# Adding the residual in an accumulating transfer, with later ready times in the order planner

## Chip, cores and metric

The kernel runs on 8 cores of one Trainium2 chip. Every core executes the same program on its own two sequences of 2048 tokens, without talking to the others. The metric is the device time of the slowest core in microseconds (us); lower is better.

## What is computed

A two-layer encoder trunk. Each layer is a token mixer and a gated MLP, and each of the four has a norm in front of it and one behind it ("sandwich"). The reference, cut to what matters here:

```
for i in range(DEPTH):                       # DEPTH = 2
    hn = _rmsnorm(h, g_pre_mix)
    mix = _windowed_gqa(hn, ...) if i == 0 else _short_conv_mixer(hn, ...)
    h = h + _rmsnorm(mix, g_post_mix)        # residual add
    f = _conv_glu_ffn(_rmsnorm(h, g_pre_ffn), ...)
    h = h + _rmsnorm(f, g_post_ffn)          # residual add
```

With 1024 channels, 16 heads of 64, windows of 128 tokens to each side, 2816 hidden units, and float32 inputs and output. There are four residual adds for each token.

## The kernel before, in words

Activations are kept transposed: 128 channels on the partitions, tokens along the free dimension. The 1024 channels are 8 chunks (`NCH`). The 4096 tokens of a core are 8 tiles of 512. Tiles 0, 2, 4, 6 go through stream 0 and tiles 1, 3, 5, 7 through stream 1; the two streams have their own tile `x` (float32, 8 chunks), weight ring (5 slots) and 3 PSUM banks each, and their work is interleaved on the engines so that one can compute while the other is between two stages. Two more banks serve side work: norm, q, k, v and attention of the tiles to come (`a_norm`, `a_kv`, `a_q`, `a_att`), which is spread over the streams' stages by `hook` and `spread`.

A tile passes four sections: attention output (`wo`), MLP of layer 0, short convolution, MLP of layer 1. Each ends in `down`: for each of 8 output chunks m, 8 or 22 matmuls into one bank; ScalarE squares it (`sq`) and writes the scaled value into `x`; a matmul with ones (`ps<-sq,ones`) sums the squares over the channels. Then ScalarE makes the factor `rs`, and for each chunk c VectorE multiplies `x` by `rs`, VectorE adds the residual, and the result is stored to `hd` in DRAM (or to `yT` behind the last section). The residual comes by a transfer from `hd` (from `xT` in `wo`) into one of the four buffers that `gs` and `gc` have in a stream, so the loads of chunks 4 to 7 start only when the adds of chunks 0 to 3 have let the buffers go. The next section begins with `pre_norm`: ScalarE squares the 8 chunks of `x` (`sq<-x_`), ones-matmuls sum them, `rs` again, and VectorE writes the normalised chunks in bf16, on which the matmuls of the section work. I call the stretch from `rs` of `down` to the first matmul of the next section a handover.

From layer 1 of tile 0 on the flag `late[0]` is set, and the loads of the residual and the stores are issued by GpSimd (POOL) instead of SyncE (SP); the weights stay with SP. In the last tile there are two sub-tiles (258 and 254 tokens), so the program has 36 passes through the adding loop of `down`, 288 chunks. 31 passes are built with `late[0]` set.

The order of instructions on each engine is written by a list scheduler when the program is built (`Graph.schedule`). It takes each operation at the time when it holds it to be ready, smallest due time `vt` first. It charges 0.55 us for the issue of a transfer on POOL, bytes/300e3 us for moving it (one transfer behind the other, all queues together), and 2.0 us till it has landed; `LAT` 0.1 us from engine to engine and `LAT_PE` 0.6 us from TensorE. On the chip each engine then runs its list in order, whatever the real times are: an instruction whose input is late holds all behind it.

Of the kernel before, what the change touches and what calls it, by code (L numbers as in the profile page):

```python
# [15 lines left out]
NCH = 8  # L16
# [51 lines left out]

class Op:
    __slots__ = ("eng", "fn", "dur", "vt", "preds", "dsem", "nbytes", "tab", "idx",  # L70
                 "succ", "left", "ready", "tok", "know", "pen")

    def __init__(self, eng, fn, dur, vt, dsem, nbytes, tab, pen):
        self.pen = pen
# [73 lines left out]
class Graph:  # L148
    TABLE_LOAD = 1.3
    LAT = 0.1  # L150
    LAT_PE = 0.6

    def __init__(self, engs):
        self.ops = []
        self.engs = engs
        self.vt = 0.0

    def op(self, eng, fn, dur, reads=(), writes=(), dsem=None, nbytes=0, tab=None, after=(), pen=3.0):
        o = Op(eng, fn, dur, self.vt, dsem, nbytes, tab, pen)
        o.idx = len(self.ops)  # L160
        p = o.preds
        for b in reads:
            if b.w is not None:
                p.add(b.w)
            if b.excl:
                for t in b.r:
                    if t.eng is not eng:
                        p.add(t)
        for b in writes:
            p.update(b.r)  # L170
            if b.w is not None:
                p.add(b.w)
        p.update(after)
        if dsem is not None:
            if dsem.prev is not None:
                p.add(dsem.prev)
            dsem.prev = o
        for b in reads:
            b.r.append(o)
        for b in writes:  # L180
            b.w = o
            b.r = []
        p.discard(o)
        self.ops.append(o)
        return o

    def schedule(self):
        for o in self.ops:
            o.succ = []
            o.left = len(o.preds)  # L190
            o.ready = 0.0
        for o in self.ops:
            for q in sorted(o.preds, key=lambda q: q.idx):
                q.succ.append(o)
        for e in self.engs:
            e.now = {}
            e.later = []
            e.free = 0.0
        for o in self.ops:
            if o.left == 0:  # L200
                push(o.eng.later, (0.0, o.vt, o.idx, o))
        dma_free = 0.0
        table = None
        order = []
        n = len(self.ops)
        while len(order) < n:
            best = None
            for e in self.engs:
                if not e.later and not any(e.now.values()):
                    continue  # L210
                while e.later and e.later[0][0] <= e.free:
                    _, v, i, o = pop(e.later)
                    push(e.now.setdefault(o.tab, []), (v, i, o))
                st = e.free if any(e.now.values()) else e.later[0][0]
                if best is None or st < best[0]:
                    best = (st, e)
            st, e = best
            while e.later and e.later[0][0] <= st:
                _, v, i, o = pop(e.later)
                push(e.now.setdefault(o.tab, []), (v, i, o))  # L220
            pick = None
            for tab, hp in e.now.items():
                if not hp:
                    continue
                key = hp[0][0] + (hp[0][2].pen if tab is not None and tab != table else 0.0)
                if pick is None or key < pick[0]:
                    pick = (key, tab)
            tab = pick[1]
            _, _, o = pop(e.now[tab])
            if tab is not None and tab != table:  # L230
                table = tab
                st += self.TABLE_LOAD
            e.free = st + o.dur
            if o.dsem is not None:
                dma_free = max(dma_free, e.free) + o.nbytes / 300e3
                fin = dma_free + 2.0
            else:
                fin = e.free
            order.append(o)
            for q in o.succ:  # L240
                if q.eng is e:
                    lat = fin if e.is_pe else fin + self.LAT
                else:
                    lat = fin + (self.LAT_PE if q.eng.is_pe else self.LAT)
                if lat > q.ready:
                    q.ready = lat
                q.left -= 1
                if q.left == 0:
                    push(q.eng.later, (q.ready, q.vt, q.idx, q))
        return order  # L250
# [46 lines left out]
def t_dve(n, rate=1):  # L297
    return (151 + n / rate) / 960.0
# [36 lines left out]

def f_memset(ap, v):
    return lambda e: e.memset(ap, v)


def f_dma(out, in_):  # L340
# [25 lines left out]
def build_program():  # L366
# [27 lines left out]
    with contextlib.ExitStack() as es:  # L394
# [8 lines left out]
        g = Graph(engs)  # L403
# [3 lines left out]
        def dsem(n):  # L407
            d = DSem(sem(n))
            all_dsems.append(d)
            return d  # L410
# [8 lines left out]
        class Stream:  # L419
            def __init__(self, i):  # L420
                self.i = i
                self.x = sb(f"x{i}_", [128, NCH, XW], F32)
                self.xbf = self.x[:, :, :].bitcast(BF16)
                self.act = sb(f"act{i}_", [128, NFF, XW], BF16)
                self.gs = ring(f"gs{i}_", 2, [128, XW], F32, True)
                self.yc = ring(f"gc{i}_", 2, [128, 512], F32, True)
                self.hl = Ring([self.gs.items[0], self.yc.items[0], self.gs.items[1], self.yc.items[1]])
                self.w = ring(f"w{i}_", 5, [128, 1024], BF16, True)
                self.sq = ring(f"sq{i}_", 2, [128, 512], BF16)
                self.rs = ring(f"rs{i}_", 1, [128, 512], F32)  # L430
                self.xB = [[Buf() for _ in range(2)] for _ in range(NCH)]
                self.actB = [[Buf() for _ in range(2)] for _ in range(NFF)]
                self.frontB = [Buf() for _ in range(2)]
                self.st = [[dsem(f"d_st{i}_{c}_{p}") for p in range(2)] for c in range(NCH)]
                self.st2 = [[dsem(f"d_su{i}_{c}_{p}") for p in range(2)] for c in range(NCH)]
                self.after = ()
                for k, it in enumerate(self.hl.items):
                    it.sw = dsem(f"d_hs{i}_{k}")
# [370 lines left out]
                tap(2, 0, na)  # L809
            return y  # L810

        def down(st, subs, ph_lag, l, gj, nk, wsrc, movs, res, dst):

            info = []
            for sub in subs:
# [2 lines left out]
            for m in range(NCH):  # L818
# [10 lines left out]
                for bk, (sub, a0, n, ss) in zip(bks, info):  # L829
                    c0 = sub.col  # L830
                    xc = st.xcells(m, c0, c0 + n)
                    sq = st.sq.next()
                    op(ACT, f_act(sq.ap[:, 0:n], bk.ap[:, 0:n], AF.Square), t_act(n), [bk.buf], [sq.buf])
                    op(ACT, f_act(st.x[:, m, c0:c0 + n], bk.ap[:, 0:n], AF.Copy, scale=gcol(l, gj, m)),
                       t_act(n, True), [bk.buf, cstB], xc)
                    st.pool.put(bk)
                    mm(ss.ap[:, 0:n], ones[:, :], sq.ap[:, 0:n], m == 0, m == NCH - 1, [sq.buf, constB], ss.buf, n)
            for si, (sub, a0, n, ss) in enumerate(info):
                c0 = sub.col
                rs = st.rs.next()  # L840
                rstd(ss, n, rs)
                st.pool.put(ss)
                for c in range(NCH):
                    hl = st.hl.next()
                    for (dst_ap, src_ap, nb, rb) in res(c, a0, n, hl.ap):
                        dma(dst_ap, src_ap, nb, rb, [hl.buf, hl.edge], hl.dsem, hl.sw, st.after)
# [2 lines left out]
                    op(DVE, f_tt(xv, xv, rs.ap[:, 0:n], ALU.mult), t_dve(n), xc + [rs.buf], xc)  # L849
                    op(DVE, f_tt(xv, xv, hl.ap[:, 0:n], ALU.add), t_dve(n), xc + [hl.buf, hl.edge], xc)  # L850
                    for (dst_ap, src_ap, nb, wb) in dst(c, a0, n, xv):
                        dma(dst_ap, src_ap, nb, xc, wb, st.st[c][si], st.st2[c][si])

        def split_seq(a0, n):
            if a0 < S < a0 + n:
# [24 lines left out]
        def ffn(st, t, subs, l):  # L880
# [7 lines left out]
            for j in range(NFF):  # L888
                sg = load_w(st.w, ("gu", l, 2 * j), bgu[l, 2 * j], wgu[l, 2 * j], 1024)
                su = load_w(st.w, ("gu", l, 2 * j + 1), bgu[l, 2 * j + 1], wgu[l, 2 * j + 1], 1024)  # L890
                for ge in ges:
# [15 lines left out]
            yield from down(st, subs, lag + 1, l, 3, NFF,  # L907
                            lambda m, k0, kn: (("d", l, m, k0), bd[l, m, :, k0 * 128:(k0 + kn) * 128],
                                               wd[l, m, :, k0 * 128:(k0 + kn) * 128]), from_act(st),
                            res_h, dst_h if l == 0 else dst_y)  # L910

        def conv_layer(st, t, subs):
            ph, lag = 1, LAG[1]
# [51 lines left out]
                late[0] = True  # L965
                yield from ffn(st, t, subs, 1)

        def spread(fn, v0, span):
            i0 = len(g.ops)
            keep = g.vt  # L970
            fn()
            n = len(g.ops) - i0
            for i in range(n):
                g.ops[i0 + i].vt = v0 + span * i / max(1, n)
            g.vt = keep
# [18 lines left out]
        def hook(t, what, l):  # L994
            if t >= 6:
                return
            if what == "wo" and t % 2 == 0:
                spread(lambda: side_qkv1(t + 2), g.vt, 160.0)
            elif what == "conv" and t % 2 == 0:
                spread(lambda: side_qkv2(t + 2), g.vt, 150.0)  # L1000
            elif what == "gu" and t % 2 == 1:
                last = silus[t, l]
                spread(lambda: a_att(t + 1 + l, s_pool, o_pool, [last]), g.vt, 130.0 if l == 0 else 76.0)

        rope_tables()

# [148 lines left out]
```

How the kernel before makes its waits and increments, by code:

```python
def replay(eng, e):  # L281
    for it in eng.seq:
        if it[0] == "w":
            e.wait_ge(it[1], it[2])
        else:
            it[1](e).then_inc(it[2], it[3])
```

## Time and profile before

| what | value |
|---|---|
| time, median of 3 runs | 3417.72 us (3417.7 to 3425.12) |
| time of the profiled execution | 3423.03 us |
| span of its slowest core (core 1) | 3421.5 us |
| spans of the 8 cores | 3369.0 to 3421.5 us |
| granted TensorE clock of core 1, mean | 0.956 of full speed |
| TensorE (PE) busy | 3069.8 us, 90% of the span |
| VectorE (DVE) busy | 1872.1 us, 55% |
| ScalarE (ACT) busy | 1911.8 us, 56% |
| GpSimd (POOL) busy | 423.0 us, 12% |
| moved by the DMA engines | 606.75 MB |

Busy times of the engines overlap, so they don't add up to the span. The engine whose busy share is near one is the one to look at; what the others do matters where it waits for them. The granted clock says at which share of full speed the chip let TensorE run.

### The profile page before, as it was taken

What the parts mean: (1) busy time and instruction counts of PE and PEld (TensorE: products, weight loads), DVE (VectorE), ACT (ScalarE), POOL (GpSimd) and SP (SyncE); (2) the same over time, 40 slices, a digit from 0 to 9 for tenths busy, and PEclk for the clock granted to TensorE, in tenths of its full rate; (3) what the DMA queues carried; (4) which work ended last, traced back from release to release, by engine and by line L of the source; (5) the groups of instructions that cost most, each with busy time, mean ns of one, the idle gap of its engine ahead of it and who ended that gap; (6) DMA issues with size and microseconds to landing.
All of it is one profiled execution on the core that took longest, in us unless ns stands there. A gap on an engine that the chain in (4) does not pass through costs nothing.

```text
span 3421.5 us, 52625 instructions; the slowest of 8 cores (3369.0 to 3421.5 us)
## 1 busy us (share of the span) xinstructions
PE 3069.8 (90%) x14792; PEld 1426.0 (42%) x14792; DVE 1872.1 (55%) x3590; ACT 1911.8 (56%) x3653; POOL 423.0 (12%) x795
## 2 busy tenths in 40 slices
PE   4788899888999899999899989999899989989895
PEld 1223343333433344434343334433343356655564
DVE  5455643556535563456643775466663666355752
ACT  2667645455447654555646764555545775345652
POOL 1000010111211110011101110111001110121102
PEclk9789999999999999999999999999999999999997
DMA  7467898989986766556655665555556555555554
GB/s 173 107 173 175 212 214 220 209 205 218 212 214 183 205 176 177 156 154 189 194 165 161 193 197 165 169 157 170 153 154 170 175 158 160 180 168 169 164 166 134
DMA packets 306361, 606.75 MB, mean 177 GB/s; under 512 B 39586, under 2 KB 62114, under 8 KB 306082
## 3 DMA queue, kind: packets, MB, share of 16 engines
q1 hardware_dynamic: 237410, 422.97, 41.9%
q0 software_dynamic: 68672, 180.43, 22.9%
q8 instruction: 130, 2.13, 0.3%
q14 instruction: 149, 1.22, 0.1%
HBM read 535.35 MB, written 116.13 MB: 190 GB/s over the span
## 4 chain that ended last, share of the span: by engine, by line
PE 70%; DMA 17%; issue 4%; ACT 4%; DVE 3%; POOL 1%; SPq 0%; DVEq 0%; ACTq 0%; POOLq 0%
PE ps L306 70%; DMA xs<-xT 4%; DMA gs<-hd 3%; DMA w<-bgu 2%; DVE x_ L319 2%; DMA gs<-xT 1%; DMA w<-wgu 1%; DMA yT<-x_ 1%; DMA w<-win 1%; ACT rs L315 1%; DMA gc<-hd 1%; POOL hd L341 1%; DMA wq<-wqk 1%; ACT rec L315 1%; DMA bgu<-w 0%
## 5 line engine op out<-in xcount | busy, mean ns | idle before, releaser
L306 PE MATMUL ps<-x_,w 128*128 128x512 bf16 (+7 forms) x8064 | 1690.0, 361 | 78.7 <-DVE act_ L319 23.0
L306 PEld LDWEIGHTS ps<-x_,w 128*128 128x128 bf16 x8064 | 787.5, 99 | 876.7 <-issue 168.8
L306 PE MATMUL ps<-act_,w 128*128 128x512 bf16 (+6 forms) x3744 | 819.2, 357 | 8.8 <-DMA w<-wd 5.7
L329 DVE SCALAR_TENSOR_TENSOR gc<-gs,cst_sb,gc 128x512 f32<-128x512 f32 (+10 forms) x1018 | 656.9, 653 | 181.1 <-ACT gc L315 134.0
L306 PEld LDWEIGHTS ps<-act_,w 128*128 128x128 bf16 x3744 | 357.7, 98 | 364.3 <-issue 46.8
L315 ACT ACTIVATE gs<-ps 128x512 f32<-128x512 f32 (+4 forms) x396 | 214.5, 546 | 374.1 <-PE ps L306 372.4
L315 ACT ACTIVATE gc<-gs,cst_sb 128x512 f32<-128x512 f32 (+6 forms) x468 | 312.0, 672 | 114.2 <-DVE gs L319 80.9
L319 DVE TENSOR_TENSOR act_<-act_,ps 128x512 bf16<-128x512 bf16 (+5 forms) x396 | 245.8, 627 | 184.0 <-ACT act_ L315 87.2
L315 ACT ACTIVATE act_<-gc 128x512 bf16<-128x512 f32 (+5 forms) x396 | 227.4, 578 | 160.8 <-DVE gc L329 147.0
L315 ACT ACTIVATE pt<-ps 128x512 bf16<-128x512 f32 x368 | 216.5, 595 | 123.5 <-PE ps L306 120.0
L315 ACT ACTIVATE sq<-ps 128x512 bf16<-128x512 f32 (+8 forms) x288 | 157.7, 548 | 200.7 <-PE ps L306 198.9
L306 PE MATMUL ps<-sq,ones 128*128 128x512 bf16 (+7 forms) x504 | 185.4, 375 | 80.3 <-ACT gs L315 43.8
L333 DVE COPY hs<-gs 128x2 f32<-128x2 f32 x416 | 69.2, 168 | 313.4 <-ACT gs L315 306.7
L306 PE MATMUL ps<-hns,wq 128*128 128x512 bf16 x640 | 186.3, 411 | 51.3 <-DVE hns L329 21.0
L319 DVE TENSOR_TENSOR x_<-x_,rs 128x512 f32<-128x512 f32 (+8 forms) x288 | 168.9, 627 | 83.7 <-ACT rs L315 82.0
L341 POOL DMA_DIRECT2D hd<-x_ x176 | 95.5, 543 | 835.4 <-DVE x_ L319 785.2
L315 ACT ACTIVATE x_<-ps,cst_sb 128x512 f32<-128x512 f32 (+8 forms) x288 | 182.9, 636 | 17.0 <-DMA yT<-x_ 14.7
L315 ACT ACTIVATE sq<-x_ 128x512 bf16<-128x512 f32 (+6 forms) x216 | 122.7, 580 | 124.3 <-DVE x_ L319 107.9
L315 ACT ACT_TABLE_LOAD x115 | 147.5, 1283 | 40.5 <-PE ps L306 14.5
L306 PE MATMUL ps<-q,k 64*128 64x512 bf16 x368 | 144.6, 400 | 15.7 <-ACT pt L315 15.2
L319 DVE TENSOR_TENSOR q<-ps,rec 64x512 bf16<-64x512 f32 x128 | 87.5, 683 | 119.1 <-ACT rec L315 80.7
L306 PE MATMUL ps<-q,w 128*128 128x512 bf16 (+2 forms) x576 | 141.1, 369 | 11.4 <-ACT x_ L315 10.6
(81 smaller groups left out, 2115.4 us busy)
## 6 DMA issues: line engine op xcount, KB each, us to landing
w<-bgu SPq DMA_DIRECT2D x616, 256.0 KB, 3.0
w<-bd SPq DMA_DIRECT2D x224, 256.0 KB, 3.0
w<-bin SPq DMA_DIRECT2D x168, 256.0 KB, 2.8
hd<-x_ POOLq DMA_DIRECT2D x128, 256.0 KB, 5.8
w<-wgu POOLq DMA_DIRECT2D x88, 256.0 KB, 6.8
bgu<-w SPq DMA_DIRECT2D x88, 256.0 KB, 5.7
w<-bd SPq DMA_DIRECT2D x112, 192.0 KB, 2.8
wq<-bqk SPq DMA_DIRECT2D x70, 256.0 KB, 3.5
```

Of the source, the lines that this page charges most:

```text
L306: return lambda e: e.matmul(out, lhsT=lhsT, rhs=rhs, start=start, stop=stop)
L315: return lambda e: e.activation(out=out, in_=in_, func=func, **kw)
L319: return lambda e: e.tensor_tensor(out=out, in0=in0, in1=in1, op=o)
L329: return lambda e: e.scalar_tensor_tensor(out=out, in0=in0, scalar=scalar, in1=in1, op0=o0, op1=o1)
L333: return lambda e: e.tensor_copy(out=out, in_=in_)
L341: return lambda e: e.dma_start(out=out, in_=in_)
```

## The change

Two things are changed together. First, in each pass of `down` built with `late[0]` set, save those behind layer 1's MLP of tiles 6 and 7 (`tail`), VectorE's add is gone: behind the multiplication GpSimd issues a transfer from DRAM that adds into `x` where it lies (`accum_op=ALU.add`), and the store of the chunk follows it. The residual needs no `gs` or `gc` buffer there. These are 28 passes, 224 chunks. Second, the planner holds operations to be ready later: 1.5 us more behind any transfer (`LAT_DMA`), 1.5 us more for the ones-matmuls of `down` save the last, and 2.5 us more for each step of the side work on q, k and v that takes its input from another engine.

```
     LAT_PE = 0.6
+    LAT_DMA = 1.5
...
+        o.slack = self.slack
...
-                    lat = fin + (self.LAT_PE if q.eng.is_pe else self.LAT)
+                    lat = fin + (self.LAT_PE if q.eng.is_pe else self.LAT) + q.slack
+                if o.dsem is not None:
+                    lat += self.LAT_DMA
...
+def f_dma_add(out, in_):
+    return lambda e: e.dma_start(out=out, in_=in_, accum_op=ALU.add)
...
-                self.st2 = [[dsem(f"d_su{i}_{c}_{p}") for p in range(2)] for c in range(NCH)]
+                self.st2 = [dsem(f"d_su{i}_{c}") for c in range(NCH)]
+                self.ac = [dsem(f"d_ac{i}_{c}") for c in range(NCH)]
...
-        def down(st, subs, ph_lag, l, gj, nk, wsrc, movs, res, dst):
+        def down(st, subs, ph_lag, l, gj, nk, wsrc, movs, res, dst, tail=False):
...
+                    g.slack = 1.5 if m < NCH - 1 else 0.0
                     mm(ss.ap[:, 0:n], ones[:, :], sq.ap[:, 0:n], m == 0, m == NCH - 1, [sq.buf, constB], ss.buf, n)
+                    g.slack = 0.0
...
                 for c in range(NCH):
+                    if late[0] and not tail:
+                        xv = st.x[:, c, c0:c0 + n]
+                        xc = st.xcells(c, c0, c0 + n)
+                        op(DVE, f_tt(xv, xv, rs.ap[:, 0:n], ALU.mult), t_dve(n), xc + [rs.buf], xc)
+                        for (dst_ap, src_ap, nb, rb) in res(c, a0, n, xv):
+                            op(POOL, f_dma_add(dst_ap, src_ap), 0.55, rb, xc, dsem=st.ac[c], nbytes=nb)
+                        for (dst_ap, src_ap, nb, wb) in dst(c, a0, n, xv):
+                            dma(dst_ap, src_ap, nb, xc, wb, st.st[c][si], st.st2[c])
+                        continue
...
-                            res_h, dst_h if l == 0 else dst_y)
+                            res_h, dst_h if l == 0 else dst_y, l == 1 and t >= 6)
...
-        def spread(fn, v0, span):
+        def spread(fn, v0, span, slack=0.0):
...
-                spread(lambda: side_qkv1(t + 2), g.vt, 160.0)
+                spread(lambda: side_qkv1(t + 2), g.vt, 160.0, 2.5)
             elif what == "conv" and t % 2 == 0:
-                spread(lambda: side_qkv2(t + 2), g.vt, 150.0)
+                spread(lambda: side_qkv2(t + 2), g.vt, 150.0, 2.5)
```

## Rows read from the trace of the kernel before

**Rows 1.** Busy by stretch: us, then PE, PEld, DVE, ACT, POOL; clock, DMA share, GB/s

```profile
0.00:600.00 600.00, 492.73 (x2015) 194.78 (x2016) 309.63 (x561) 335.27 (x595) 57.48 (x110) 0.91 0.76 182
600.00:3421.00 2821.00, 2577.09 (x12779) 1231.22 (x12777) 1562.44 (x3029) 1576.53 (x3058) 365.55 (x685) 0.96 0.63 176
```

**Rows 2.** Waits of TensorE from 600 us on: total us, times, longest

```profile
PE ps L306 <- ACT gs L315: 44.2, 23, 5.3
PE ps L306 <- ACT sq L315: 33.8, 24, 4.8
PE ps L306 <- DVE act_ L319: 18.2, 14, 3.7
PE ps L306 <- DVE hns L329: 13.6, 10, 3.6
PE ps L306 <- DVE t L319: 12.3, 7, 6.6
...
PE ps L306 <- ACT x_ L315: 10.6, 4, 4.2
...
PE ps L306 <- ACT sqs L315: 6.0, 6, 1.9
PE ps L306 <- ACT qb L315: 5.5, 8, 1.6
```

**Rows 3.** Ones-matmuls alone from 600 us on, and idle before them by releaser

```profile
L306 PE MATMUL ps<-sq,ones x450: 268/379/635, 602.1 to 3385.1; 128*128 128x512 bf16 x106, 128*128 128x258 bf16 x22, 128*128 128x510 bf16 x5, 128*128 128x254 bf16 x5
...
  ACT gs L315: 38.8, 16
  ACT sq L315: 33.8, 24
```

**Rows 4.** Chain of waits, a handover at 1455 to 1492 us: start, us

```profile
1465.80 6.65 DMA gs<-hd
```

**Rows 5.** Timeline of VectorE, same stretch: start, us, operation, idle before

```profile
1462.70 1.29 DVE L319 TENSOR_TENSOR x_<-x_,rs 128x512 f32<-128x512 f32 x2
...
1472.55 0.69 DVE L319 TENSOR_TENSOR x_<-x_,gs 128x512 f32<-128x512 f32 x1 [3.74 <-DMA gs<-hd]
...
1479.58 0.68 DVE L319 TENSOR_TENSOR x_<-x_,gc 128x512 f32<-128x512 f32 x1
```

**Rows 6.** Timeline of ScalarE, then of TensorE, same stretch

```profile
1473.33 0.63 ACT L315 ACTIVATE sq<-x_ 128x512 bf16<-128x512 f32 x1 [2.92 <-DVE x_ L319]
...
1474.11 0.58 PE L306 MATMUL ps<-sq,ones 128*128 128x512 bf16 x1 [3.18 <-ACT gs L315]
```

**Rows 7.** Transfers from 600 us on: count, size, median us to landing

```profile
hd<-x_ POOLq DMA_DIRECT2D x128, 256.0 KB, 5.8
...
gs<-hd POOLq DMA_DIRECT2D x68, 256.0 KB, 6.0
gc<-hd POOLq DMA_DIRECT2D x68, 256.0 KB, 6.5
```

**Rows 8.** Adds of the residual on VectorE from 600 us on

```profile
L319 DVE TENSOR_TENSOR x_<-x_,gs 128x512 f32<-128x512 f32 (+7 forms) x132 | 82.4, 624 | 104.0 <-DMA gs<-hd 84.9 <-DMA gs<-xT 18.8
```

**Rows 9.** Timeline of ScalarE, then of TensorE, tile 2 begins at 1020 us

```profile
1021.31 0.69 ACT L315 ACTIVATE x_<-ps,cst_sb 128x512 f32<-128x512 f32 x1 [4.72 <-DMA yT<-x_]
...
1022.25 3.57 PE L306 MATMUL ps<-q,w 128*128 128x512 bf16 x8 [3.87 <-ACT x_ L315]
```

**Rows 10.** Waits of GpSimd's queue, whole span

```profile
POOL hd L341 <- DVE x_ L319: 785.2, 68, 61.8
...
POOL xs L341 <- DVE hns L329: 94.0, 23, 17.3
```

**Rows 11.** Busy by stretch, a handover of tile 7 (columns as in rows 1)

```profile
3155.00:3195.00 40.00, 28.86 (x156) 15.13 (x155) 27.77 (x71) 28.50 (x60) 14.97 (x28) 0.87 0.52 168
```

More of the change, by code:

```diff
@@ L70 @@
     __slots__ = ("eng", "fn", "dur", "vt", "preds", "dsem", "nbytes", "tab", "idx",
-                 "succ", "left", "ready", "tok", "know", "pen")
+                 "succ", "left", "ready", "tok", "know", "pen", "slack")
     def __init__(self, eng, fn, dur, vt, dsem, nbytes, tab, pen):
@@ L156, in __init__ @@
         self.vt = 0.0
+        self.slack = 0.0
     def op(self, eng, fn, dur, reads=(), writes=(), dsem=None, nbytes=0, tab=None, after=(), pen=3.0):
@@ L851, in down @@
                     for (dst_ap, src_ap, nb, wb) in dst(c, a0, n, xv):
-                        dma(dst_ap, src_ap, nb, xc, wb, st.st[c][si], st.st2[c][si])
+                        dma(dst_ap, src_ap, nb, xc, wb, st.st[c][si], st.st2[c])
         def split_seq(a0, n):
@@ L966, in stream @@
                 yield from ffn(st, t, subs, 1)
-        def spread(fn, v0, span):
+        def spread(fn, v0, span, slack=0.0):
             i0 = len(g.ops)
             keep = g.vt
+            g.slack = slack
             fn()
+            g.slack = 0.0
             n = len(g.ops) - i0
@@ L997, in hook @@
             if what == "wo" and t % 2 == 0:
-                spread(lambda: side_qkv1(t + 2), g.vt, 160.0)
+                spread(lambda: side_qkv1(t + 2), g.vt, 160.0, 2.5)
             elif what == "conv" and t % 2 == 0:
-                spread(lambda: side_qkv2(t + 2), g.vt, 150.0)
+                spread(lambda: side_qkv2(t + 2), g.vt, 150.0, 2.5)
             elif what == "gu" and t % 2 == 1:
                 last = silus[t, l]
-                spread(lambda: a_att(t + 1 + l, s_pool, o_pool, [last]), g.vt, 130.0 if l == 0 else 76.0)
+                spread(lambda: a_att(t + 1 + l, s_pool, o_pool, [last]), g.vt, 130.0 if l == 0 else 76.0, 0.0)
         rope_tables()
```

## The prediction

> **What bounds the kernel now.** I read the busy times by stretch first, then TensorE's waits, then one handover in the timelines of four engines, then the landing times of the transfers, and last the places where a tile's `x` is used again.
>
> TensorE sets the time. Up to 600 us it is a start of its own, in which weights are cast and the DMA engines are busy at 0.76; the change reaches little of it (the flag `late[0]` is set late in that stretch), so I cost nothing there. From 600 us on TensorE works 2577.1 of 2821 us and stands still for 243.9 us [rows 1]. The second loss is the clock: 0.96 granted over the same stretch. What is missing is 0.04 x 2821 = 113 us of full-speed time (99 to 127, as the figure is rounded). It is granted in full where TensorE is never idle and less where it stands: in the handover of tile 7 it is 0.87, with TensorE busy 28.9 of 40 us [rows 11]. So an idle microsecond takes about 0.4 more with it (99 / 243.9), and I multiply any idle time won or lost by 1.4. All there is to win is then about 340 us.
>
> Who ends the idle time? The two largest names are ACT gs and ACT sq, 44.2 and 33.8 us [rows 2]. The instructions they hold are mostly ones-matmuls: 38.8 + 33.8 = 72.6 us in 40 waits stand before these alone [rows 3]. One handover shows what is behind them. The multiplications begin at 1462.70; the add of chunk 4 waits 3.74 us until 1472.55 for its residual [rows 5], whose load was issued at 1465.80, when a buffer came free, and took 6.65 us [rows 4]; ScalarE squares at 1473.33, and TensorE, which has been standing for 3.18 us, goes on at 1474.11 [rows 6]. The page writes "ACT gs" for it, the neighbour of that square in ScalarE's list. Before that ones-matmul TensorE's list had nothing more: the planner had counted on the load after 0.55 + 0.87 + 2.0 = 3.4 us (262144 bytes / 300e3 is 0.87), and 6.65 - 3.4 = 3.2 us is just what TensorE stood. The largest part of the loss is a plan that takes transfers to be faster than they are.
>
> **The change, part by part.**
>
> *Handovers.* An add into `x` can be issued when its multiplication is done; no buffer is awaited. The trace has no accumulating transfer, so its landing is the open price. The nearest rows are the plain load of the same bytes, 6.0 and 6.5 us, and the store that reads the same tile, 5.8 us [rows 7]. Below: it can't land before a plain load, 6.0. Above: a read of `x` and a load in series, 5.8 + 6.5 = 12.3 us. I take 6.5, as the bytes that come out of DRAM and go into SBUF are those of the load. The planner now charges 0.55 + 0.87 + 2.0 + 1.5 = 4.9 us, so the shortfall falls from 3.2 to 1.6 us, and I halve the 72.6 us: -36 us. At 12.3 us it would be 7.4.
>
> The length of a handover: the eighth add ended at 1480.3 [rows 5]. With accumulation eight multiplications of 0.6 us end near 1467.5, the last issue near 1468.1, and 6.5 us later it has landed, at 1474.6; at 12.3 us it is 1480.4. So in the handover shown the new chain isn't longer than the old one, for it has one round of transfers behind `rs` where the old had loads, adds, and loads again. Chunks 0 to 3, whose residuals lay ready before, come later, and TensorE's list must hold other work for that time. It can: the other stream is in its matmuls. I cost this at nothing; if the cover is missing it is up to 6 us at each handover.
>
> The Trainium skill (Collectives: The Full Stack, The bandwidth ceiling) says that an add in a transfer is slow not by the adding but because two sources are read over the same ring, which halves the rate. By it an accumulation would have a landing near 2 x 6.5 = 13 us, and the sum below would end on the slower side. No row here shows an accumulation, so I keep it as a rival.
>
> *Side work.* Each step of q, k and v is planned 2.5 us later. TensorE's waits for it are hns 13.6, t 12.3, sqs 6.0 and qb 5.5, together 37.4 us in 31 waits, 1.2 us each [rows 2]. A margin of 2.5 covers most of such waits if other matmuls are ready; not all are, and one waits 6.6. I take half: -19 us (none to 37). The work itself finishes later, but it has the time of a whole tile until its attention is due, so that costs nothing. The slack of the ones-matmuls of `down` removes little, since the long waits in rows 3 are those behind a load, as in the handover above; nothing.
>
> *VectorE.* 224 adds of 624 ns go [rows 8], 140 us. VectorE stands idle 1259 of 2821 us [rows 1], so I cost this at nothing. What it can give at most is the 18.2 us that TensorE waits for VectorE's act_ [rows 2].
>
> *`x` used again.* Behind layer 1's MLP the store to `yT` starts only when the accumulation has landed, and the next tile's first `down` can't write `x` before the store has been read out. Already ScalarE waits for that store until 1021.31, and TensorE stands 3.87 us [rows 9]; in all 10.6 us in four waits [rows 2]. Six such places get the accumulation (tiles 0 to 5). The chain grows by up to 6.5 us, of which the planner knows 4.9. I take 2.5 us each: +15 us (none to 6 x 6.5 = 39).
>
> *POOL's queue.* Accumulations take the place of loads one for one, 0.54 us of issue each. The stores now wait on POOL for a landing rather than for an add, 1.6 us longer than planned, and behind them stand the next accumulations and the loads of `xs` and of weights still to be cast. POOL is busy 366 of 2821 us and waits mostly for `x` [rows 1, 10], so it has room: +3 us. The other way round, loads of `gs` no longer block it; nothing.
>
> *Bytes.* 224 reads of 256 KB from SBUF are 59 MB more on DMA engines at 0.63 [rows 1]; SP's weight loads have five slots of cover. Nothing.
>
> **The sum.** -36 - 19 + 15 + 3 = -37 us idle, x 1.4 = -52 us. The profiled execution took 3423.03 us (span 3421.5), so 3371 us. The median of the runs shown is 5.3 us under it: 3366 us, 1.5% less.
>
> **The rivals.**
>
> *The accumulation is slow (chance 0.25, slower).* Place: the squares of `pre_norm` behind 22 accumulated handovers. The shortfall is the landing less 4.9 us, and at 8.1 us it is the 3.2 of today; that is the point from which it decides, as the other terms cancel. At 10 us each handover stands 1.9 us more: 22 x 1.9 = +42, with -19 and +15 and +3 as above +41, x 1.4 = +57: 3475 us. At 12.3 us it is 22 x 4.2 = +92, with a `yT` term of 30: +106 x 1.4, some 3566 us. For it: all eight are issued within 5 us of one another, beside the weight loads. Against it: plain loads among as many stores landed in 6.65 us [rows 4].
>
> *The gain is given back (0.15, no change).* A later ready time removes a wait only if something else is ready. A stream alone has three banks, and chunks 0 to 3 come later than before. If the planner leaves a gap of 1.5 us at 22 handovers (+33), the first term is gone: -4 us, 3412 us. For it: waits for act_, 18.2 us, are already those of a stream with too few banks.
>
> *All of it comes (0.12).* The accumulation lands as planned, and the shorter chain tells: -72.6 - 37.4, x 1.4 = -154: 3264 us. For it: the chain ends 5.7 us earlier at 6.5 us landing. Against it: the `yT` term, and the exposed handovers of tile 7 (11 us idle in 40, rows 11), where the other stream has only one section left.
>
> *My forecast (0.48)*: its own range is 3320 to 3405.
>
> **Numbers.** About 0.3% (10 us) is what a measurement of this kernel can tell from no change. Faster: 0.48 + 0.12 = 0.60. Same: 0.13, most of the second rival. Slower: 0.27, the first rival and the rest. The range reaches from half-way into the third rival, 3290, to an accumulation of some 10.5 us, 3490; I leave 0.08 above and 0.07 below.
>
> **What the profile after would show.** Accumulations landing in 6 to 8 us (right), over 8.1 (wrong, slower). Idle time before ones-matmuls near 36 us from 600 us on; the four waits for side work near 19; ACT x_ near 25. VectorE's busy time 140 us lower. The granted clock up by 0.01. If ones-matmul waits fall but act_ and other waits rise by as much, the second rival holds. I would be wrong by size if the clock doesn't follow the idle time.

## The result, and the profile after

The changed kernel takes 3406.92 us in the median where the kernel before takes 3422.93 in the same comparison; the ratio is 0.9954, interval [0.9937, 0.9972]. That is some 16 us, or 0.5%, where I forecast 1.5%. It lies inside my range, the sign is right, and the size is less than a third of the forecast. In the execution profiled with this comparison one die had been slower than the other, so I read the profile of the same kernel from a second one, in the first experiment below (3399.76 us, span of the slowest core 3398.2, ratio 0.9953 [0.9918, 0.9988]).

The head of the page, to set beside the table ahead of the prediction:

```profile
span 3398.2 us, 51979 instructions; the slowest of 8 cores (3359.9 to 3398.2 us)
...
PE 3070.7 (90%) x14792; PEld 1425.8 (42%) x14792; DVE 1754.8 (52%) x3366; ACT 1877.2 (55%) x3629; POOL 505.5 (15%) x795
```

VectorE lost 224 instructions and 117 us. POOL issues as many transfers as before, 795 instructions, but is busy 82 us longer. The busy times by stretch (columns as in rows 1):

```profile
600.00:3398.00 2798.00, 2589.22 (x12801) 1234.86 (x12801) 1448.96 (x2813) 1538.85 (x3036) 449.16 (x688) 0.97 0.68 178
```

TensorE stands for 208.8 us behind 600 us (2798 less 2589.22), where it was 243.9 [rows 1]. So in the slowest core 35 us of idle time went, nearly the 37 I had summed. The terms are others, though. TensorE's waits in that stretch:

```profile
PE ps L311 <- ACT sq L320: 105.3, 83, 4.5
PE ps L311 <- ACT x_ L320: 10.8, 4, 3.8
PE ps L311 <- DVE x_ L334: 10.3, 11, 2.0
PE ps L311 <- ACT gs L320: 8.2, 12, 2.6
...
PE ps L311 <- DVE act_ L324: 7.1, 6, 2.3
```

and before the ones-matmuls alone:

```profile
  ACT sq L320: 105.3, 83
  ACT gs L320: 6.3, 7
```

Those were 72.6 us in 40 waits [rows 3]; they are 111.6 us in 90. The four waits for side work, 37.4 us [rows 2], are gone to the last. The wait for act_ fell from 18.2 to 7.1, and the one for `x` used again stayed, 10.6 and 10.8.

The slowest core is at the upper end in both traces. Over all eight cores the idle time before the ones-matmuls is 60.8 to 72.6 us before and 92.9 to 111.6 us after, with medians of 64.9 and 98.0.

Why the ones-matmuls wait longer stands in the list of transfers from 600 us on:

```profile
x_<-hd POOLq DMA_DIRECT2D x128, 256.0 KB, 10.3
hd<-x_ POOLq DMA_DIRECT2D x128, 256.0 KB, 9.3
```

and among POOL's groups:

```profile
L346 POOL DMA_DIRECT2D x_<-hd x168 | 156.8, 1643 | 1046.8 <-DVE x_ L324 945.2 <-DVE pt L324 69.1 <-DVE hs L338 32.5
```

An accumulation lands 10.3 us after its issue (plain loads: 6.0 and 6.5 [rows 7]), and 168 of them keep POOL busy for 156.8 us, 0.93 us each, where a plain one takes 0.54. (The mean of 1643 ns in that row is the length of one record; records of neighbours overlap, so the time for each is the busy time divided by the count.) The stores, too, land later, 9.3 instead of 5.8.

One handover shows how it reaches TensorE. POOL first, then ScalarE, then TensorE (start, us, operation, idle before it):

```profile
2249.24 6.22 POOL L346 DMA_DIRECT2D x_<-hd  x7 [61.26 <-DVE x_ L324]
...
2254.93 0.63 ACT L320 ACTIVATE sq<-x_ 128x512 bf16<-128x512 f32 x1 [0.87 <-DMA x_<-hd]
2257.18 0.63 ACT L320 ACTIVATE sq<-x_ 128x512 bf16<-128x512 f32 x1 [0.65 <-DMA x_<-hd]
2259.30 0.63 ACT L320 ACTIVATE sq<-x_ 128x512 bf16<-128x512 f32 x1 [0.88 <-DMA x_<-hd]
...
2269.42 0.63 ACT L320 ACTIVATE sq<-x_ 128x512 bf16<-128x512 f32 x1 [1.22 <-DMA x_<-hd]
...
2260.08 0.38 PE L311 MATMUL ps<-sq,ones 128*128 128x512 bf16 x1 [0.67 <-ACT sq L320]
2262.00 0.38 PE L311 MATMUL ps<-sq,ones 128*128 128x512 bf16 x1 [1.12 <-ACT sq L320]
2263.62 0.38 PE L311 MATMUL ps<-sq,ones 128*128 128x512 bf16 x1 [1.25 <-ACT sq L320]
```

The first accumulation has landed after 5.7 us, near what the planner charges. The last square begins 14.5 us after the first, so the eight follow one another at some 2.1 us, while VectorE delivers a chunk each 0.6 us and POOL issues one each 0.9. In the handover of before TensorE waited 3.2 us for one square and 0.3 for another; here it waits seven times, 0.2 to 1.3 us each, because the shortfall grows from chunk to chunk. In this stretch the DMA engines are full (their share is the last but one column):

```profile
2249.00:2270.00 21.00, 15.93 (x65) 5.58 (x63) 13.83 (x28) 12.74 (x23) 11.12 (x16) 1.00 0.99 228
```

### The profile page after: what moved, and what is told of

It is laid out like the page before. It is cut to its first block, busy times and chain, and to the rows that moved or that the text cites. A ratio compares the mean times of both kernels' runs of the same rounds, so it can differ in the third digit from the quotient of the medians.

```text
span 3472.7 us, 51979 instructions; the slowest of 8 cores (3370.8 to 3472.7 us)
## 1 busy us (share of the span) xinstructions
PE 3101.0 (89%) x14792; PEld 1428.8 (41%) x14792; DVE 1758.3 (51%) x3366; ACT 1882.4 (54%) x3629; POOL 505.5 (15%) x795
## 3 DMA queue, kind: packets, MB, share of 16 engines
q0 software_dynamic: 84672, 180.43, 28.5%
## 4 chain that ended last, share of the span: by engine, by line
PE 67%; DMA 19%; ACT 5%; issue 4%; DVE 2%; POOL 2%; SPq 1%; DVEq 0%; ACTq 0%; POOLq 0%
PE ps L311 67%; DMA x_<-hd 5%; DMA hd<-x_ 2%; DMA w<-bgu 2%; DMA x_<-xT 2%; DMA w<-wgu 1%; DMA yT<-x_ 1%; POOL x_ L346 1%; SPq L350 1%; DVE x_ L324 1%; DMA gs<-hd 1%; DMA wq<-bv 1%; ACT rec L320 1%; ACT pt L320 1%; ACT L320 1%
## 5 line engine op out<-in xcount | busy, mean ns | idle before, releaser
L311 PE MATMUL ps<-x_,w 128*128 128x512 bf16 (+7 forms) x8064 | 1707.2, 362 | 91.3 <-DVE x_ L334 26.8
L346 POOL DMA_DIRECT2D x_<-hd x168 | 156.5, 1640 | 1055.8 <-DVE x_ L324 948.2
L320 ACT ACTIVATE sq<-ps 128x512 bf16<-128x512 f32 (+7 forms) x288 | 157.6, 549 | 253.2 <-PE ps L311 251.6
L320 ACT ACTIVATE x_<-ps,cst_sb 128x512 f32<-128x512 f32 (+7 forms) x288 | 183.6, 638 | 28.7 <-DMA yT<-x_ 22.0
L311 PE MATMUL ps<-hns,wq 128*128 128x512 bf16 x640 | 178.4, 400 | 17.2 <-DVE hns L334 5.4
L334 DVE SCALAR_TENSOR_TENSOR x_<-x_,cst_sb,rs 128x512 bf16<-128x512 f32 (+6 forms) x216 | 138.4, 692 | 101.9 <-ACT rs L320 65.0
## 6 DMA issues: line engine op xcount, KB each, us to landing
x_<-hd POOLq DMA_DIRECT2D x128, 256.0 KB, 10.3
```

The lines of the kernel that those rows point to most:

```text
L311: return lambda e: e.matmul(out, lhsT=lhsT, rhs=rhs, start=start, stop=stop)
L320: return lambda e: e.activation(out=out, in_=in_, func=func, **kw)
L334: return lambda e: e.scalar_tensor_tensor(out=out, in0=in0, scalar=scalar, in1=in1, op0=o0, op1=o1)
L346: return lambda e: e.dma_start(out=out, in_=in_, accum_op=ALU.add)
```

## Experiments

Each kernel was timed in five rounds beside the kernel before; ratios are to the kernel before, with a 95% interval. Theory A: the gain is the planner's, and the accumulation gives part of it back because it is charged 4.9 us and lands in 10. The rival theories, B, C and D, stand in the expectations. All waits are those of the profiled core from 600 us on, where nothing else is said.

### Both parts again, and each alone

The first is the changed kernel itself.

> The changed kernel once more, for a profile to set beside the parts. Both theories: 0.993 to 0.997 of the time before, accumulations landing at a median near 10 us, idle time before ones-matmuls from 600 us on 85 to 105 us.

Measured: 0.9953 [0.9918, 0.9988]; landing 10.3 us; ones-matmul idle 111.6 us, a little over what was expected. This is the profile read above.

Later ready times alone:

```
-                    if late[0] and not tail:
+                    if False:
```

> Later ready times alone; the residual is still added by VectorE. Theory A (the gain is the planner's, the accumulation takes part of it back because it lands 5 us later than charged): 0.980 to 0.990 of the time before, ones-matmul idle 30 to 50 us, waits for the side work near 5 us. Theory B (the accumulation gives the gain by unburdening VectorE and by the single round of transfers, the planner gives little): 0.997 to 1.003. Theory C (the two overlap: either alone gives about what both give): 0.993 to 0.997.

Measured: 0.982 [0.9783, 0.9857]. Its waits, from 600 us on:

```profile
PE ps L311 <- ACT sq L320: 38.7, 33, 5.1
PE ps L311 <- ACT gs L320: 28.5, 14, 4.1
PE ps L311 <- DVE act_ L324: 9.8, 10, 2.3
```

The side work's waits are gone here too. So all of the gain of the change, and more, is in its planner half; with the accumulation on top the time is 0.9953 / 0.982 = 1.0135 times that, and the two intervals lie apart. Theories B and C fall. Ones-matmul idle came down to 63 us, less far than I expected.

Accumulation alone:

```
-    LAT_DMA = 1.5
+    LAT_DMA = 0.0
...
-                    g.slack = 1.5 if m < NCH - 1 else 0.0
+                    g.slack = 0.0
...
-                spread(lambda: side_qkv1(t + 2), g.vt, 160.0, 2.5)
+                spread(lambda: side_qkv1(t + 2), g.vt, 160.0)
...
-                spread(lambda: side_qkv2(t + 2), g.vt, 150.0, 2.5)
+                spread(lambda: side_qkv2(t + 2), g.vt, 150.0)
```

> Accumulating transfers alone, ready times as before. The planner charges 3.4 us for a landing of about 10, a shortfall of 6.6 us where it was 3.2. Theory A: slower, 1.010 to 1.035 of the time before (22 handovers x 3.4 us x 1.4 = +105 us at most), ones-matmul idle above 110 us. Theory B: 0.985 to 0.997. Theory C: 0.993 to 0.997.

Measured: 1.0062 [1.003, 1.0095], slower, as theory A has it in sign; its size was put too high (1.010 at least). Ones-matmul idle is 109.2 us, just under the 110 expected, and the place where `x` is used again costs more:

```profile
PE ps L311 <- ACT sq L320: 101.0, 91, 2.6
PE ps L311 <- ACT x_ L320: 20.6, 4, 7.6
```

That second row is the `yT` term of the prediction: 20.6 us without the planner's margin, 10.8 with it, 10.6 before. One thing doesn't fit theory A: both halves together charge a landing 1.5 us more than this kernel does, and the ones-matmul idle is the same (medians of the eight cores 100.8 here, 98.0 with both). That first part of the missing charge moved nothing there; why, these runs don't show. The waits for side work fell here to 11.8 us though nothing was changed for them, so not all of their fall in the changed kernel is the slack's.

### The accumulation priced against a plain load

```
-    return lambda e: e.dma_start(out=out, in_=in_, accum_op=ALU.add)
+    return lambda e: e.dma_start(out=out, in_=in_)
```

> The changed kernel with each accumulating transfer made a plain load into the same place, with the same waits and the same planned order. It leaves out the 224 residual adds (x is overwritten). It prices the accumulation itself. Theory A: the load lands in 6 to 7.5 us instead of 10, POOL's issue takes 0.54 us, ones-matmul idle falls below 50 us and the time is 0.978 to 0.988 of before. If instead the burst of eight behind one another is what makes the landing long, it stays at 9 us or more and the time at 0.993 to 0.997.

This kernel leaves out the 224 residual adds.

Measured: 0.967 [0.962, 0.972]. The same order on every engine, the same waits, the same bytes out of DRAM, and 2.8% less time than with both parts. The load in its place, in the list of transfers from 600 us on:

```profile
x_<-hd POOLq DMA_DIRECT2D x128, 256.0 KB, 7.7
```

POOL's group:

```profile
L346 POOL DMA_DIRECT2D x_<-hd x168 | 89.9, 538 | 1062.5 <-DVE x_ L324 942.7 <-DVE pt L324 70.6 <-DVE hs L338 44.5
```

And a handover, POOL's issues and the first and last square:

```profile
2220.70 3.71 POOL L346 DMA_DIRECT2D x_<-hd  x7 [62.15 <-DVE x_ L324]
...
2225.74 0.63 ACT L320 ACTIVATE sq<-x_ 128x512 bf16<-128x512 f32 x1 [1.12 <-DMA x_<-hd]
...
2237.91 0.63 ACT L320 ACTIVATE sq<-x_ 128x512 bf16<-128x512 f32 x1
```

So of the 3.8 to 4.3 us by which an accumulation lands later than the loads of before, about a third (7.7 against 6.0 and 6.5) comes with the place, a burst of eight in this order of the list, which a plain load has as well, and 2.6 us belong to the adding. The stores behind them land after 8.1 us, so most of their delay (5.8 to 9.3) comes with the place too. Of POOL's time 0.40 us an issue is the adding's (0.93 less 0.53). The squares of this handover spread over 12.2 us, those of the one above over 14.5. Ones-matmul idle is 56.0 us, half of that with accumulation; I had expected under 50, and a landing of 6 to 7.5.

The DMA engines are nearly as full in this burst, but they move more:

```profile
2220.00:2241.00 21.00, 16.96 (x70) 6.37 (x70) 13.60 (x28) 14.44 (x28) 8.56 (x16) 1.00 0.94 260
```

That is 260 GB/s where it was 228. It holds for the other handovers of these two cores as well: in the 18 us from the first of five or more issues in a row the share is 0.95 to 1.06 and the rate 187 to 240 GB/s in fourteen bursts with accumulation, 0.85 to 1.00 and 231 to 335 GB/s in ten with plain loads. So the DMA engines are full or nearly so during a burst in both kernels, and with the adding they move less in the same time. One reserve: without the adds `x` holds other numbers. That these matter to the clock isn't shown, and nothing points to it: its mean over the cores is 0.970 here, as in the next kernel, which computes everything.

### Charging the accumulation as it is

```
-                    lat += self.LAT_DMA
+                    lat += self.LAT_DMA + o.extra
...
-                            op(POOL, f_dma_add(dst_ap, src_ap), 0.55, rb, xc, dsem=st.ac[c], nbytes=nb)
+                            acc = op(POOL, f_dma_add(dst_ap, src_ap), 0.95, rb, xc, dsem=st.ac[c], nbytes=nb)
+                            acc.extra = 4.0
```

> The changed kernel with the accumulating transfer charged as measured: 0.95 us for its issue and 4.0 us more till it has landed (9.3 us in all instead of 4.9). Theory A (what TensorE loses at handovers is the shortfall of the plan, and other work is there to fill): ones-matmul idle falls from about 100 to 50 us or less and the time to 0.980 to 0.989 of before. Theory D (the long handover itself costs: there isn't enough other work, so idle time only changes its name): ones-matmul idle falls, total idle does not, 0.993 to 0.999.

Measured: 0.9767 [0.9703, 0.983]. This rests on three runs. The accumulations are hardly faster (9.4 us to landing for those from `hd`, where it was 10.3, and 10.5 for those from `xT`, where it was 9.5), and the time is 1.9% under that with both parts. Before the ones-matmuls only this is left:

```profile
  ACT sq L321: 17.9, 20
  ACT gs L321: 3.4, 3
```

The squares of a handover no longer wait for a transfer. Here POOL's eight issues, and the first and last square:

```profile
2159.41 7.11 POOL L347 DMA_DIRECT2D x_<-hd  x8 [78.57 <-DVE x_ L325]
...
2170.16 0.63 ACT L321 ACTIVATE sq<-x_ 128x512 bf16<-128x512 f32 x1
...
2178.90 0.63 ACT L321 ACTIVATE sq<-x_ 128x512 bf16<-128x512 f32 x1 [0.18 <-PE ps L312]
```

Theory A holds in the main: there is other work for TensorE, it only has to stand in the list at the right place. Part of theory D is true as well. Ones-matmul idle fell by 90 us in the profiled core, and all its idle time behind 600 us only from 208.8 to 192.9. That last figure is too high, for this core's trace lacks some matmuls (12572 beside 12808 weight loads). In the six cores of each trace that lack none, all idle time fell from 198.0 to 165.5 us in the median, by 33, while ones-matmul idle fell from 98.0 to 20.1 (all eight cores). So more than half of it came back under other names, act_ and the weight loads above all:

```profile
PE ps L312 <- DVE act_ L325: 27.5, 17, 5.1
PE ps L312 <- DMA w<-bgu: 18.4, 9, 3.6
```

The clock helps: granted 0.968 in this core's mean, against 0.961.

To see whether that charge does it alone, I took all other later ready times away and kept a landing of the same length for the accumulation:

```
-    LAT_DMA = 1.5
+    LAT_DMA = 0.0
...
-                            acc.extra = 4.0
+                            acc.extra = 5.5
```

(with the slacks at zero as in the accumulation alone).

> The same landing charge for the accumulation, all other charges as in the kernel before. Theory A (the shortfall of the accumulation is the term that was mis-sized): 0.980 to 0.992, ones-matmul idle under 50 us where accumulation with the old charges had 109. Theory D (idle time only changes its name): 0.998 to 1.008.

Measured: 0.9938 [0.99, 0.9976], 1.2% under the accumulation with the old charges (1.0062), and ones-matmul idle 25.6 us instead of 109.2. That idle time went as A says; the time lies between what A and D gave, and all idle time fell by 35 us only (medians of the complete cores, 226.8 to 192.1). Waits for side work (25.1 us) and for weights (w<-bgu 24.0 us) remain.

### Which later ready time gives the planner's gain

Adds on VectorE in all of these. The side slack alone (`LAT_DMA` 0, the ones-matmuls' slack 0):

> Adds on VectorE, and of the later ready times only the 2.5 us for the side work on q, k and v. If this half carries the planner's gain, 0.983 to 0.990 with the waits for side work under 10 us and ones-matmul idle near 70; if the charge of transfers carries it, 0.993 to 0.999.

Measured: 0.9951 [0.9911, 0.9992], the waits for side work 0.2 us, ones-matmul idle 86.8 us. The charge behind transfers alone (`LAT_DMA` 1.5, no slack):

> Adds on VectorE, and of the later ready times only the 1.5 us behind transfers. If the charge of transfers carries the gain, 0.983 to 0.990 with ones-matmul idle near 40 us and the waits for side work near 35; if the side work carries it, 0.993 to 0.999.

Measured: 0.9768 [0.9721, 0.9815], better than expected. Before the ones-matmuls:

```profile
  ACT gs L320: 28.9, 14
  ACT sq L320: 18.0, 23
```

46.9 us, where it was 72.6 [rows 3]. The charge carries the gain. The side slack brings 0.5% alone and nothing that can be told beside the charge (0.982 with all of it, 0.9768 without; the intervals overlap).

With POOL's transfers charged 2.0 us more:

```
-                    lat += self.LAT_DMA
+                    lat += 3.5 if o.eng.name == 'pool' else self.LAT_DMA
```

> Adds on VectorE, later ready times, and transfers issued by GpSimd charged 2.0 us more (3.5 instead of 1.5). Loads of the residual would then be charged 6.9 us for a landing of 5.5 to 6.5. Theory A: a little better than the plan alone (0.982): 0.972 to 0.981, ones-matmul idle 63 down to 20 to 40 us. Theory D: 0.980 to 0.988.

Measured: 0.9835 [0.9778, 0.9891], no better, with 53.6 us before the ones-matmuls and 27.3 us for act_. A charge of 2.5 for all transfers and no slack:

> Adds on VectorE, every transfer charged 2.5 us more instead of 1.5, no other slack. If more margin is better as long as the charge is under the landing of 6 to 7 us: 0.966 to 0.975, ones-matmul idle 47 down to 30 us. If 1.5 is already past the best (charging POOL's transfers 3.5 gave 0.9835): 0.976 to 0.986.

Measured: 0.9746 [0.9692, 0.98], the lowest ratio of a kernel that computes everything, but not to be told from 1.5 (0.9768). Its ones-matmul idle is 67.0 us, not the 30 of the expectation that its time agrees with, so more margin than 1.5 isn't shown to work in the way that I thought.

Last, the accumulation charged, with 1.5 us behind all other transfers and without slack:

> Accumulation charged as measured (0.95 us issue, 5.5 us behind the transfer) and 1.5 us behind all other transfers, but without the slack of the side work and of the ones-matmuls. If the side slack is worth something beside right charges, 0.978 to 0.990 with waits for side work near 20 us; if it only pushes other work away (as plan alone, 0.982, against transfer charge alone, 0.977), 0.965 to 0.976.

Measured: 0.9798 [0.9756, 0.9841], side waits 21.7 us. It can't be told from 0.9767 with the slack. So four versions take 2.0 to 2.5% less than the kernel before and 1.6 to 2.1% less than the changed one: adds on VectorE with 1.5 or 2.5 us behind transfers, and accumulation with its own charge, with or without slack. Between adds on VectorE and accumulation, each with right charges, no difference is left that these runs can tell.

## Why the prediction was right or wrong

**The step that failed** is the price in "Handovers": "I take 6.5, as the bytes that come out of DRAM and go into SBUF are those of the load". The landing is 10.3 us, and the shortfall against the 4.9 us charged is 5.4, not 1.6. The term was put at -36 us and is +39 (72.6 to 111.6). The rival "the accumulation is slow" had +42 for a landing of 10 us with its point of decision at 8.1. Its mechanism is the one that happened; its price of +57 us after all terms isn't, because other terms came out better than I had them. The upper bound of 12.3 us held.

Over all eight cores the term is +33 (64.9 to 98.0).

What the price left out is how full the DMA engines are. In the handover shown ahead of the prediction, whose load I took as a witness against the rival, their share was 0.73 (columns as in rows 1); in the burst of eight it was 0.99:

```profile
1465.00:1486.00 21.00, 15.80 (x57) 5.23 (x56) 15.52 (x30) 14.37 (x27) 7.52 (x14) 0.84 0.73 225
```

Its form was off too. I took one wait for each handover, as before. The accumulations come one behind the other at 2.1 us, so the waits are small and many (83, longest 4.5). By the landing of the first one, 5.7 us, my price would have been right; it is the eighth that counts. "All eight are issued within 5 us of one another" stood in the rival, and I gave it too little weight: the plain load in the same burst lands in 7.7. The rule in it, that TensorE stands for what the landing exceeds the charge, is borne out in direction only: a charge 1.5 us higher left the idle time where it was, and one 4.4 us higher still took four fifths of it.

**Handover length**: I had it 5.7 us shorter, by 6.5 us from the last issue. In the handover shown the first multiplication was at 2247.11 and the last square began at 2269.42, 22.3 us. Before it was 1462.70 to some 1481.3, 18.6 us. It is longer by 3.7 us, and it is covered where the planner knows of it, as the charged version shows.

**Side work**: -19 us forecast, -37 measured (37.4 to 0; median of the cores -35). The slack alone does the same to that wait (0.2 us left).

**VectorE**: costed at nothing, with 18.2 us as the most. The wait for act_ fell by 11 us; but it fell by 12 with the charge alone (6.2 us left) and adds on VectorE, so it isn't shown to be the missing adds. Yet nothing may have been too little: with the plain load, which has no adds, one round of transfers and the same ready times, the ratio is 0.967 where adds on VectorE give 0.982. The accumulation in its place costs 2.8%. The 1.5% in between is not priced so well, for the order of the list differs there too, and with adds on VectorE the order alone takes the ratio from 1 down to 0.9746. How it divides between VectorE, the round of transfers and the order these runs don't tell. VectorE's busy time fell by 117 us and not by 140: a full add's record is 0.69 us long, but two in a row start 0.60 apart, and 56 of the 224 are smaller.

**The wait for `x`, used again**: +15 us forecast, nothing measured in the slowest core, where it was long before the change; the median of the cores rose from 3.7 to 10.2 us, +7. Without the planner's margin it is +10 in both, so the chain did grow, and the margin covered a part at most.

**POOL's queue**: +3 us forecast for stores held back. I had the issue at 0.54 us; it is 0.93, and POOL is busy 82 us more.

**Bytes**: costed at nothing. The DMA share rose from 0.63 to 0.68 behind 600 us. As a mean that left room, but in each burst the engines are full, and there the cost is part of the landing above. TensorE's waits for weights didn't rise.

**What I had not summed**: waits for weights fell from 35.3 to 13.5 us in all, which I can't assign; they move by more between kernels that differ in the order alone (13.5 to 50.8 us among the five with accumulation).

**The sum**: in the slowest core idle time behind 600 us fell by 35 us against 37 forecast, by accident of two large terms that were both wrong, +39 for -36 and -37 for -19, and two that weren't there. The other cores don't repeat it. These are medians of the cores of one execution each, us, from 600 us on; "all idle" is of the six cores in each trace that lack no matmuls:

| kernel | span | all idle | ones-matmuls | side work | act_ | `x` again | weights |
|---|---|---|---|---|---|---|---|
| before | 3395.7 | 214.6 | 64.9 | 34.9 | 18.1 | 3.7 | 27.5 |
| both parts | 3381.7 | 198.0 | 98.0 | 0 | 8.5 | 10.2 | 13.1 |
| accumulation alone | 3413.8 | 226.8 | 100.8 | 16.1 | 9.8 | 13.9 | 17.3 |
| later ready times alone | 3343.2 | 162.4 | 62.9 | 0 | 12.0 | 1.3 | 21.6 |
| transfer charge alone | 3332.7 | 162.0 | 50.8 | 18.2 | 7.0 | 0 | 18.5 |
| plain load | 3294.0 | 131.9 | 41.4 | 0 | 9.0 | 0 | 16.6 |
| accumulation charged | 3323.9 | 165.5 | 20.1 | 3.1 | 28.3 | 6.9 | 38.5 |

By them idle time fell by 17 us, half of the forecast, and the span by 14, which goes with the 16 us of the comparison. My factor of 1.4 was the smaller error: on 17 us of idle time it gives 23. For the four versions whose span fell by 50 us or more it is 1.0 (later ready times), 1.2 (transfer charge, plain load) and 1.5 (accumulation charged). The granted clock rose from 0.956 to 0.961 in the slowest core, half of the 0.01 forecast. Which core is the slowest changes, and the start before 600 us moves too, so a forecast to 20 us can't be made from one core's idle time.

**A plan that takes transfers to be faster than they are** was the diagnosis, and it was right: 1.5 us more behind transfers and nothing else gives 0.9768.

The Trainium skill (Collectives: The Full Stack, The bandwidth ceiling) says that an add in a transfer is slow because of its second source read. The page says it of the steps of a collective's ring. Here the direction is borne out, and in the landing the factor of two isn't: 10.3 us against 7.7 for the plain load in the same place. The share of the transfers' queue on POOL rose from 23.8% of 3314.5 us with the plain load to 26.7% of 3398.2, which is 118 us of all 16 engines, 0.53 us for each of 224 accumulations. A plain 256 KB takes 1.15 us of all 16 engines on that queue (23.8% of 3314.5 us for 180.43 MB), so an accumulation takes about 1.5 times that, by this estimate. Whether the rest is the second read or the adding itself no run here separates.

## What to carry to other kernels

When the order is fixed ahead by a planner, compare what it charges for each kind of transfer with the landing in the trace, in the burst in which it runs and for the last of the burst, before changing what the engines do. A change of operation and a change of charges that come together should be timed apart: here one gave 1.8% and the other took most of it back. Taking work off an engine into a transfer has its own price in issue time, DMA time and landing. Here it was more than the work taken off was worth while the planner didn't know of it, and about as much when it did. And read a wait that a forecast rests on in all cores: the slowest one gave 35 us of idle time saved where the median was 17.

## What the runs showed of the hardware that was not expected

An accumulating transfer of 256 KB (128 rows of 2 KB, float32, DRAM into SBUF) takes POOL 0.93 us to issue where a plain one takes 0.54. In a burst of eight it lands in 10.3 us where the plain one lands in 7.7, and in the burst shown the DMA engines, with the weight loads, were at 0.99 moving 228 GB/s, where with plain loads they moved 260 at 0.94. The packets of POOL's queue rose by 16000, 71 for each accumulation, with the bytes as counted unchanged (180.43 MB):

```profile
q0 software_dynamic: 84672, 180.43, 26.7%
```
